# Moving the memory projections, the first loads and the last scalings of a fused encoder block

## The edit

Tile 0 of x (4 MB) is loaded whole, in four pieces, before any weight; then come v's four panels in halves of 1 MB, each with a semaphore of its own, and then tile 1 of x and the memory. In both passes v's panels are taken in the order (0, 0), (0, 1), (1, 0), (1, 1). The steps of the memory are reordered to k, fq, vv, fv: all k and fq stand in the projections, vv and fv in the scores and in P V. The normed memory (1 MB in bf16) is stored to HBM and comes back before the scores; K stays in SBUF, and V is formed in SBUF where it is used. In the last down projection of pass 1, tile 0 runs four panels ahead of tile 1 (three before, as still in pass 0), and VectorE scales two chunks of tile 0 after each of the last six sums of tile 1 instead of four after each of two.

```diff
-KV_AFTER = {("a", 0): 2, ("a", 1): 2, ("u", 0): 2, ("a", 2): 2, ("u", 1): 2, ("a", 3): 3, ("u", 2): 3, ("u", 3): 1,
-            ("wo", 0): 1, ("wo", 1): 1, ("wo", 2): 1, ("wo", 4): 1, ("sc", 1): 1, ("sc", 2): 1, ("sc", 4): 1,
-            ("sc", 10): 1, ("sc", 11): 1, ("sc", 13): 1, ("sc", 14): 1, ("pv", 0): 2, ("pv", 1): 2}
+KV_AFTER = {("a", 0): 1, ("a", 1): 2, ("u", 0): 2, ("a", 2): 2, ("u", 1): 2, ("a", 3): 2, ("u", 2): 1, ("u", 3): 2,
+            ("wo", 0): 1, ("wo", 2): 1, ("sc", 1): 1, ("sc", 2): 1, ("sc", 3): 1, ("sc", 4): 1, ("sc", 5): 1,
+            ("sc", 6): 1, ("sc", 10): 1, ("sc", 11): 1, ("sc", 12): 1, ("sc", 13): 1, ("sc", 14): 1, ("sc", 15): 1,
+            ("pv", 0): 2, ("pv", 1): 2}
...
-    return ("k", "vv", "fq", "fv")[st // 8], st % 8
+    return ("k", "fq", "vv", "fv")[st // 8], st % 8
...
-LAST_DOWN = tile_order(8, 3)
+
+AHEAD = [3, 4]
+LAST_DOWN = [tile_order(8, n) for n in AHEAD]
 
 SCORES = [(hf, blk) for hf in range(2) for blk in range(8)]
 
-V_PARTS = [[(0, 0), (1, 0), (0, 1), (1, 1)], [(0, 0), (0, 1), (1, 0), (1, 1)]]
+V_PARTS = [(0, 0), (0, 1), (1, 0), (1, 1)]
 
...
-        vT = room[1][:, 12 * T:16 * T].bitcast(BF16).rearrange("p (c m) -> p c m", c=KC)
 
         room_st = [r[:, c * T:(c + 2) * T].bitcast(BF16) for r, c in
-                   ((room[0], 8), (room[0], 10), (room[1], 12), (room[1], 14))]
+                   ((room[1], 12), (room[1], 14), (room[0], 8), (room[0], 10))]
 
 
         ymt = [ym[:, t * KC:(t + 1) * KC, :] for t in range(2)]
         pT = ym[:, 0:KC, :].rearrange("p (k two) n -> p k (two n)", two=2)
-        vback = ym[:, 24:32, :].rearrange("p c (two m) -> p (c two) m", two=2)
-        kback = ym[:, 16:20, :].rearrange("p c (two m) -> p (c two) m", two=2)
+        vT = ym[:, 16:24, :].rearrange("p c (two m) -> p (c two) m", two=2)
+        hmback = ym[:, 24:32, :].rearrange("p c (two m) -> p (c two) m", two=2)
...
         def fold_place(st):
 
-            if st <= 20:
-                i = min(st - 16, 3)
-                return room_st[i], room_stored[i]
-            return ring_st[(st - 21) % 2], ring_stored[(st - 21) % 2]
+            if st < 16:
+                return room_st[st % 4], room_stored[st % 4]
+            return ring_st[st % 2], ring_stored[st % 2]
 
         def fold_free(eng, st):
 
-            if st in (16, 17):
-                eng.wait_ge(*summed.at("vv", 15))
-            elif st in (18, 19):
-                eng.wait_ge(*vt_stored.at())
-            elif st == 20:
-                eng.wait_ge(*room_stored[3].at(19))
-            elif st in (21, 22):
+            if st in (10, 11):
+                eng.wait_ge(*hm_stored.at())
+            elif 12 <= st < 16:
+                eng.wait_ge(*fold_place(st)[1].at(st - 4))
+            elif st in (24, 25):
                 eng.wait_ge(*dve_out.at("wo", 0, 1, KC - 1))
-            else:
+            elif st >= 26:
                 eng.wait_ge(*fold_place(st)[1].at(st - 2))
...
-            sp.wait_ge(*act_out.at("k", 14))
-            sp.wait_ge(*dve_out.at("k", 15))
-            sp.dma_start(out=kT_d[:, :, :], in_=kT[:, KC // 2:KC, :]).then_inc(*kt_stored.tick())
-            sp.wait_ge(*summed.at("ha", 3))
-            for n in range(4):
-                stage(n)
-            sp.wait_ge(*act_out.at("vv", 14))
-            sp.wait_ge(*dve_out.at("vv", 15))
-            sp.dma_start(out=vT_d[:, :, :], in_=vT).then_inc(*vt_stored.tick())
+            sp.wait_ge(*normed_mem.at())
+            sp.dma_start(out=hm_d[:, :, :], in_=hmT).then_inc(*hm_stored.tick())
             for stg in IN_ORDER:
+                if stg == ("a", 3):
+                    sp.wait_ge(*summed.at("ha", 3))
+                    for n in range(4):
+                        stage(n)
                 for st in kv_after(0, *stg):
                     if kv_kind(st)[0] == "fq":
                         store_fold(st)
@@ -380,15 +374,13 @@
                     stage(n)
                 for st in kv_after(0, "wo", i):
                     store_fold(st)
-            sp.wait_ge(*vt_stored.at())
+            sp.wait_ge(*hm_stored.at())
             sp.wait_ge(*summed.at("wo", 0, 1, KC - 1))
-            sp.wait_ge(*kt_stored.at())
-            sp.dma_start(out=kback, in_=kT_d[:, :, :]).then_inc(*kt_back.tick())
-            sp.dma_start(out=vback, in_=vT_d[:, :, :]).then_inc(*vt_back.tick())
-            for st in range(21, 32):
+            sp.dma_start(out=hmback, in_=hm_d[:, :, :]).then_inc(*hm_back.tick())
+            for st in range(24, 32):
                 store_fold(st)
             for b in range(2):
-                sp.wait_ge(*ring_stored[b].at(30 + (b + 1) % 2))
+                sp.wait_ge(*ring_stored[b].at(30 + b))
...
-            def load_x(t, first, last):
-                for i in range(first, last):
-                    gp.dma_start(out=xR[:, t, 2 * i:2 * i + 2, :], in_=x[t, :, 2 * i:2 * i + 2, :]
+            def load_x(t):
+                for i in range(4):
+                    gp.dma_start(out=xR[:, t, 4 * i:4 * i + 4, :], in_=x[t, :, 4 * i:4 * i + 4, :]
                                  ).then_inc(*x_land[t][i].tick())
 
-            load_x(0, 0, 2)
+
+            load_x(0)
+            for i in range(8):
+                vp, kh = V_PARTS[i // 2]
+                kk = 4 * (i % 2)
+                gp.dma_start(out=wsl[i // 2][:, kk * 512:(kk + 4) * 512],
+                             in_=w_v[vp, kh, :, kk:kk + 4, :].rearrange("p k n -> p (k n)")).then_inc(*wv_land[i].tick())
+            load_x(1)
+            for i in range(2):
+                gp.dma_start(out=memT[:, 8 * i:8 * i + 8, :], in_=mem[:, 8 * i:8 * i + 8, :]).then_inc(*mem_land[i].tick())
+            gp.dma_start(out=wsT[:], in_=wsT_d.rearrange("p (h t) -> p h t", h=8)).then_inc(*C_WST.tick())
+            gp.dma_start(out=bbc[:], in_=bbc_d.rearrange("p (h t) -> p h t", h=8)).then_inc(*C_BBC.tick())
+            gp.dma_start(out=poolw[:], in_=pool_w.rearrange("g (ic p) d -> p g ic d", p=128)).then_inc(*C_POOLW.tick())
+            gp.dma_start(out=identb[:], in_=ident_d[:, :]).then_inc(*C_IDB.tick())
             for j, what in enumerate(PANELS):
+                if j < NSLOT:
+                    continue
                 s = SLOT[j]
-                if j >= NSLOT:
-                    gp.wait_ge(*summed.at("panel", BEFORE[j]))
+                gp.wait_ge(*summed.at("panel", BEFORE[j]))
+                if BEFORE[j] >= NSLOT:
                     gp.wait_ge(*w_land[s].at(BEFORE[j]))
                 if what[0] == "wqk":
-                    for st in range(16 + 4 * what[1] + 2 * what[2], 18 + 4 * what[1] + 2 * what[2]):
+                    for st in range(8 + 4 * what[1] + 2 * what[2], 10 + 4 * what[1] + 2 * what[2]):
                         gp.wait_ge(*fold_place(st)[1].at(st))
...
-                if j == 0:
-                    load_x(0, 2, 4)
...
+                        if (kind, i) == ("vv", 0):
+                            pe.wait_ge(*hm_back.at())
+                        hm = hmT if kind == "k" else hmback
                         for cc in range(2):
                             b = bank(kind, 2 * i + cc)
                             for k in range(KC):
-                                m = pe.matmul(ps[:, b, 0:NMEM], lhsT=w[:, k, cc * 128:(cc + 1) * 128], rhs=hmT[:, k, :],
+                                m = pe.matmul(ps[:, b, 0:NMEM], lhsT=w[:, k, cc * 128:(cc + 1) * 128], rhs=hm[:, k, :],
                                               start=(k == 0), stop=(k == KC - 1))
...
-                        if i == 5:
-                            pe.wait_ge(*kt_back.at())
-                        keys = kT[:, 8 * hf:8 * hf + 8, :] if i < 5 else kback
                         for cc in range(4):
                             b = bank("fq", i, cc)
                             for hh in range(2):
                                 for dc in range(4):
                                     m = pe.matmul(ps[:, b, hh * 256:(hh + 1) * 256],
                                                   lhsT=w[:, 4 * hh + dc, cc * 128:(cc + 1) * 128],
-                                                  rhs=keys[:, 4 * hh + dc, :], start=(dc == 0), stop=(dc == 3))
+                                                  rhs=kT[:, 8 * hf + 4 * hh + dc, :], start=(dc == 0), stop=(dc == 3))
...
-                            pe.wait_ge(*vt_back.at())
+                            pe.wait_ge(*act_out.at("vv", 14))
+                            pe.wait_ge(*dve_out.at("vv", 15))
...
-                if t == 0:
+                if p == 1 and t == 0:
                     landed(j)
-                arriving = p == 0 and vp == 0 and (t == 0 and kh == 0)
-                if arriving:
-                    steps = [(blk, kk) for kk in range(8) for blk in range(4 * t, 4 * t + 4)]
-                else:
-                    steps = [(blk, kk) for blk in range(4 * t, 4 * t + 4) for kk in range(8)]
-                for blk, kk in steps:
+                n = 4 if (p, t) == (0, 0) else 8
```

(43 more changed lines are left out.)

## What the kernel has to compute

```
h = rmsnorm(x, g_mix); proj = h @ w_in                      # 2048 -> 3072: a, u, v
y_pool = multiscale_pool(a)                                 # trailing means, then 256x256 maps
y_sgu  = u * (W_s rmsnorm(v) + b)                           # 128x128 position mixing per head
x = x + concat(y_pool, y_sgu) @ w_out
h = rmsnorm(x, g_xattn); m = rmsnorm(mem, g_mem)            # 256 memory tokens, 4 heads of 512
x = x + softmax((h @ w_q)(m @ w_k)^T / sqrt(512)) (m @ w_v) @ w_o
h = rmsnorm(x, g_ffn);  x = x + (silu(h @ w_gate) * (h @ w_up)) @ w_down    # d_ff 5632
return rmsnorm(x, g_final)
```

## The kernel as it stood

| | |
|---|---|
| time, median of 3 | 2827.2 us (2826.78 to 3330.37) |
| profiled execution, its own time | 2829.85 us |
| its span (slowest of 8 cores) | 2828.3 us (others from 2819.4) |
| granted TensorE clock, all cores | 0.994 to 0.995 |
| TensorE busy | 2769.5 us, 98% |
| VectorE, ScalarE busy | 1033.0 us (37%), 545.4 us (19%) |
| chain that ended last | PE 95%, DMA 3%, VectorE 1% |
| weights' DMA queue | 242.53 MB, 47.4% of 16 engines' span |

### One profiled run, no edit

How to read it: one execution, slowest core, us unless ns; L and a number is a source line. 1 busy time by engine, 2 the same in 40 slices (tenths; PEclk the granted TensorE clock), 3 DMA queues, 4 the chain that set the end, 5 groups by cost and what they waited for, 6 DMA issues and landing times.

```text
span 2828.3 us, 36513 instructions; the slowest of 8 cores (2819.4 to 2828.3 us)
## 1 busy us (share of the span) xinstructions
PE 2769.5 (98%) x13596; PEld 1315.6 (47%) x13596; DVE 1033.0 (37%) x1653; ACT 545.4 (19%) x1036; POOL 132.3 (5%) x250
## 2 busy tenths in 40 slices
PE   6999999999999999999999999999999999999996
PEld 2565555544444444444444444444444444444442
DVE  4644333622222333122354643362322222212336
ACT  4301344610000111000142023560000000000012
POOL 2000000000000000000000000000000000000000
PEclk9999999999999999999999999999999999999998
DMA  9899976845343655444479355135354444444343
GB/s 230 135 148 164 200 186 164 182 74 82 68 89 71 128 103 116 75 75 76 86 159 226 64 106 148 71 65 87 63 90 75 75 73 76 80 79 80 61 77 130
DMA packets 63868, 306.96 MB, mean 109 GB/s; under 512 B 7248, under 2 KB 8400, under 8 KB 37584
## 3 DMA queue, kind: packets, MB, share of 16 engines
q0 software_dynamic: 37344, 242.53, 47.4%
q1 hardware_dynamic: 26352, 62.09, 6.9%
HBM read 492.58 MB, written 26.74 MB: 184 GB/s over the span
## 4 chain that ended last, share of the span: by engine, by line
PE 95%; DMA 3%; DVE 1%; issue 0%; ACT 0%; POOL 0%; DVEq 0%; ACTq 0%; POOLq 0%; SPq 0%
PE ps L555 59%; PE ps L745 21%; PE ps L686 4%; PE ps L576 3%; PE ps L709 3%; PE ps L506 1%; DMA wsl<-w_v 1%; PE ps L534 1%; PE ps L522 1%; DMA wsl<-w_u 1%; DVE xT L990 1%; PE ps L546 0%; DMA wsl<-vwo_s 0%; PE ps L482 0%; PE ps L633 0%
## 5 line engine op out<-in xcount | busy, mean ns | idle before, releaser
L555 PE MATMUL ps<-hT,wsl 128*128 128x512 bf16 x6656 | 1442.8, 380 | 0.0
L555 PEld LDWEIGHTS ps<-hT,wsl 128*128 128x128 bf16 x6656 | 650.9, 98 | 785.7 <-issue 5.0
L745 PE MATMUL ps<-ym,wsl 128*128 128x512 bf16 x2816 | 609.3, 379 | 0.0
L745 PEld LDWEIGHTS ps<-ym,wsl 128*128 128x128 bf16 x2816 | 275.5, 98 | 332.8 <-issue 1.1
L942 ACT ACTIVATE sgt<-sgt 128x512 f32<-128x512 f32 x176 | 110.6, 629 | 1379.8 <-DVE sgt L1221 1379.8
L1246 DVE TENSOR_TENSOR xT<-ps,xT 128x512 f32<-128x512 f32 x192 | 132.8, 692 | 440.4 <-PE ps L745 440.4
L1221 DVE TENSOR_TENSOR sgt<-ps,rstd 128x512 f32<-128x512 f32 x176 | 121.8, 692 | 470.0 <-PE ps L555 464.1
L1232 DVE TENSOR_TENSOR ym<-ps,sgt 128x512 bf16<-128x512 f32 x176 | 121.7, 692 | 341.1 <-PE ps L555 341.1
L555 PE MATMUL ps<-ym,wsl 128*128 128x512 bf16 x1024 | 222.0, 379 | 0.0
L982 DVE TENSOR_TENSOR sqacc<-sqacc,sq 128x512 f32<-128x512 f32 (+1 forms) x255 | 170.3, 668 | 10.5 <-ACT sq L779 5.4
L555 PEld LDWEIGHTS ps<-ym,wsl 128*128 128x128 bf16 x1024 | 100.2, 98 | 119.8
(11 more groups left out here) (112 smaller groups left out, 1042.8 us busy)
## 6 DMA issues: line engine op xcount, KB each, us to landing
wsl<-w_gate POOLq DMA_DIRECT2D x44, 1024.0 KB, 10.5
wsl<-w_up POOLq DMA_DIRECT2D x44, 1024.0 KB, 9.2
xst<-x SPq DMA_DIRECT2D x128, 256.0 KB, 5.8
wsl<-w_down POOLq DMA_DIRECT2D x32, 1024.0 KB, 7.7
wsl<-w_out POOLq DMA_DIRECT2D x16, 1024.0 KB, 10.1
y<-xT SPq DMA_DIRECT2D x32, 512.0 KB, 9.3
wsl<-w_down POOLq DMA_DIRECT2D x16, 768.0 KB, 7.1
xT<-x POOLq DMA_DIRECT2D x16, 512.0 KB, 35.3
```

The costliest lines, as they stand in the source:

```text
L555: m = pe.matmul(ps[:, b, :], lhsT=w[:, k, cc * 128:(cc + 1) * 128], rhs=src[:, k, :], start=(k == 0), stop=(k == KC - 1))
L745: m = pe.matmul(ps[:, b, :], lhsT=w[:, k * PW + cc * 128:k * PW + (cc + 1) * 128], rhs=hid[t][:, k, :], start=(k == 0), stop=(k == nf - 1))
```

## Measured

About level: a run takes 0.25% more time than it did.

The changed kernel took 2835.41 us (median of nine runs, lowest 2831.43) against 2827.97 us for the kernel before: ratio 1.0025, 95% interval 1.0014 to 1.0036. It is slower by a quarter of a per cent, and just above the range. Its profiled execution took 2835.62 us; the slowest core's span is 2834.1 us (2828.3 before).

A forecast was written before the change was run, and what follows sets the result against it. TensorE, busy 98% of the span, was taken as the bound. Start -1.0, projections -4.5, scores +3.0 and end -1.8 summed to -4.3 us, so 2823 us, range 2814 to 2834.

The forecast's parts named there:

- The step that failed: Pricing of the reordered memory steps by the pace of their panels: -4.5 us in the projections, +3 in the scores.
- two late arrivals: Scores: second queries' panel loadable only after block 6, normed memory back just before block 1; +3 us on both together.
- Scores: Score blocks before P V: claimed as the place of the change's cost, +3 us.
- the two-slot pace: Scores, blocks 1 to 6: 2 MB panel wanted every 7.2 us, queries holding two of four slots; pace as in projections.
- Projections: Projections: at most two memory panels in a row instead of three, so waits of 3.0 and 1.5 us go; -4.5 us.
- Start: Tile 0 of V: first matmul at 24.5 us, one slow beginning of 3.0, end at 55.3 instead of 56.4; about -1 us.
- End: Last down projection: twelve scalings done earlier instead of eight, two ahead of the last sum; -1.8 us.
- The other side: Scores: with two slots, all ten panels between the blocks could land 1.5 us late, +15 us, giving 2835 us.

The follow-up runs named there:

- three parts of the order moved: Changed kernel, one fq step moved behind the third u panel, one behind w_out's second, six late score steps one block earlier: median 2832.32 us, ratio 1.0000.

## Afterwards

### Why the prediction was wrong

The forecast was 2823 us in 2814 to 2834; it measured 2835.41. All parts are means over the eight cores of the traces.

**Main cause.** The new order of the memory steps costs about 13 us between the first projection and P V: 2.9 us in the projections, 3.3 in w_out, 7.1 in the scores. With the order alone changed the kernel was 12.3 us longer than before; with everything but the order changed it was 9.3 us shorter. Both together are nearly the measured +3.6 us of a mean core. On the slowest core it was +5.8, since w_out grew by 5 to 8 us on four cores, where residuals came late, and by 0.7 at most on the others.

**The step that failed** is how the moved steps were priced: by the rate at which their weight panels can land, with 3 us for two late arrivals in the scores, and with nothing for VectorE, for the residuals or for the folded V Wo that goes through HBM. For the stretch from the first projection to P V the forecast had -4.5 + 0 + 3 = -1.5 us; it measured +13.3 on a mean core and +15.0 from slowest to slowest core, where the scores (+9.8 for a forecast of 3) and w_out (+6.3 for 0) are the largest misses; on a mean core it is the projections. The start and the end gave back 6.1 us more than forecast on a mean core, which hid part of the miss.

**Scores: +3 forecast, +7.1 measured.** The forecast took the two-slot pace as that of the projections and added only two late arrivals, the normed memory (no wait) and the queries' second panel (0.5 to 2.7 us, with slow matmuls behind the long ones). It did not look at P V's first panel at all. This panel holds two folds of V Wo that are stored to HBM and loaded back, and the new order computes the second of them two blocks later. On the slowest core its store took 10.9 us and the way back 6.9, and over the cores TensorE stood still 2.3 to 4.6 us there, of which 1.5 had been a wait for the softmax before. With the six late steps one block earlier this wait was 1.0 us or less and the scores 2.4 us shorter. The rest is spread over waits of 0.2 to 1.6 us for single panels and banks; it was not isolated. With three parts of the order moved, 5.4 us stayed of the 8.8 by which the scores of the changed kernel had grown on the same chip.

**w_out: nothing forecast, +3.3 measured.** The forecast counted memory panels only, not the 32 residuals that share the DMA engines and a ring of four buffers. VectorE waited for them, then TensorE for VectorE, 3.5 to 4.8 us on four cores. With one of the steps that fold Wq K^T moved from ahead of w_out into it, w_out ran without a wait on all eight cores and the kernel took 2829.2 to 2830.5 us. In that run the residuals of the fifth to the eighth sum landed 5 to 15 us after their issue, where they had needed 23 to 33 on the four cores: one weight panel and one store fewer were issued just ahead of them. Which of the two counts stays open, and on another chip, with two more parts of the order moved, one core still stopped for 3.1 us.

**Projections: -4.5 forecast, +2.9 measured.** The waits for w_u, behind three memory panels in a row, did go. But 4.5 us was the slowest core's; the mean over cores was 2.1, or 3.3 with the slow matmuls after them. And the forecast looked at DMA alone: a fold step costs VectorE two sums of 0.69 us, and behind the pooling of group 3, 6.7 us for a tile, they held a bank of PSUM back. TensorE waited 4.3 us for VectorE on every core, 2.8 of it for these sums, and on six cores lost about 1.7 us more to slow matmuls after it. With one fold step fewer at that place the next panel's matmuls waited 2.2 us for the same sums, so this cause is read from the traces and no run took it away.

**Start: -1.0 forecast, -4.2 measured.** The mechanism was right and the size off. The first matmul came at 22.4 us on the slowest core, not 24.5, and the 128 matmuls of tile 0 took 29.6 us without a pause, so that one slow beginning of 1.8 us stood where 3 was put.

**End: -1.8 forecast, -4.7 measured.** The forecast counted the scalings left over and overlooked that VectorE's two bursts of four scalings had delayed the last sum itself: the last sum of squares came 5.8 us behind the last matmul before and 3.4 us after. From that sum to the end it was 19.5 us before and 16.8 after, 2.7 less where 1.8 was forecast.

**The other side** was put at 2835 us, by ten memory panels between the score blocks (there are twelve), each 1.5 us late. The time came out there by luck: most of those panels landed in time, and the loss arose in three stretches, not in the scores alone.

### What to carry to other kernels

Work that is moved to balance one resource has to be costed on every engine and ring that it passes: here the waits for weight panels in the projections went, and VectorE's order, the residuals' ring and a round trip through HBM cost more than that. For a result that leaves for HBM and comes back, take store and load from the trace at the same load of the engines, and place the producer by the last of its parts. And add the waits of all cores before pricing their removal; the slowest core's wait is not the typical one.

### What the runs showed of the hardware

After a wait of 4.2 us the granted clock had a mean of 0.57 over 4 us, and behind waits of 2.7 to 4.2 us on the slowest core the matmuls lost another 1.2 to 1.7 us; two of eight cores lost nothing behind the same 2.8 us wait. A store of 512 KB from SBUF to HBM took 2.7 us with no weight panel on the way and 10.9 us beside one. Loads of 256 KB in w_out landed 4.2 to 32.6 us after their issue (median 16.6, slowest core); four of them took 23 to 33 us on four cores, and 5 to 15 us where one weight panel and one store fewer had been issued just ahead.

On another chip than the first, two cores ran at a granted clock of about 0.81 from 90 to 190 us in the kernel with the order alone changed, and at 1.00 later (window, busy times by engine, then PEclk):

```profile
90.00:140.00 50.00, 49.61 (x278) 25.74 (x280) 27.15 (x61) 8.73 (x22) 2.12 (x4) 0.81 0.52 103
140.00:190.00 50.00, 49.63 (x280) 27.27 (x283) 18.35 (x27) 1.91 (x5) 3.19 (x6) 0.81 0.70 114
600.00:1000.00 400.00, 398.05 (x1817) 181.32 (x1852) 113.05 (x167) 34.34 (x56) 14.87 (x28) 1.00 0.43 82
```

The lines are those of one of them. The two cores ended 24 and 33 us behind the mean of the others. On that chip the kernel before and this one, both with the old first loads, took 2851 to 2857 and 2871 to 2875 us, and the three kernels with the new first loads 2820 to 2839 us. TensorE's stops for weights in tile 0 of V are what the two kernels with the drop have in common, but no run isolated them, and no trace of the kernel before exists for that chip. The link stays open, and one number speaks against it: on the third chip one execution of a kernel with the new first loads took 2855.63 us, with two cores at a mean clock of 0.986 and 0.985, as the kernel before had it on its slowed cores (0.983 to 0.985). On that third chip the kernel before had no such cores.
